# Seven half-size products in place of eight for the gate projections of a hybrid attention decoder step

### What does this kernel compute?

```python
def in_projection(h, w_in, pos):
    nq, nkv, ng, nz, dq, dkv, iq, ik, iw, dz, mg = jnp.split(h @ w_in, cuts, axis=-1)
    ...

def mixer_out(x, gate_ada, f, o_n, o_d, w_up_nsa, w_up_dsa, w_out):
    u_n = (o_n * jax.nn.silu(f['nsa_z'])) @ w_up_nsa      # f['nsa_z'] = nz, 512 columns
    u_d = (o_d * jax.nn.silu(f['dsa_z'])) @ w_up_dsa      # f['dsa_z'] = dz, 512 columns
    g_n, g_d = jnp.split(jax.nn.sigmoid(f['merge']), 2, axis=-1)   # mg, 2 x 1024 columns
    return x + gate_ada[:, None, :] * ((g_n * u_n + g_d * u_d) @ w_out)
```

### What does the change do?

For the second z job (z1) and the four mn and md jobs, a pair of tiles (256 features, 544 tokens, 1024 deep) is cut in 2 by 2 by 2 blocks of 128 features, 512 deep and 272 tokens, and multiplied with seven block products in place of eight. The four sums of weight blocks of each pair are made by GpSimd, in place in the staging slot, one quarter (512 columns) each; the four sums of blocks of h are made once, by VectorE and GpSimd, during z0, and split there by ScalarE and VectorE. A piece is now one operand of 512 columns, 14 in a job, in four half buffers: a split may start when the piece four before has been used. ScalarE copies three partial products of each pair from PSUM, and VectorE adds them to others; the last product of a pair ends in PSUM. The loads of x and of final_g, once at the start of mn0, stand at the start of ud1, since the new tiles lie in the memory of `y`.

```diff
-PIECES = [2 if k in ("un", "ud") else 4 for k, _ in JOBS]
+BY_SEVEN = [i for i, x in enumerate(JOBS) if x == ("z", 1) or x[0] in ("mn", "md")]
+N_SUMS = 4
+OPERANDS = [((0, 0), 0), ((1, 0), 1), ((0, 0), 2), ((0, 1), 0), ((1, 0), 3), ((0, 0), 4), ((1, 1), 0)]
+PIECES = [14 if i in BY_SEVEN else 2 if k in ("un", "ud") else 4 for i, (k, _) in enumerate(JOBS)]
 FIRST = [sum(PIECES[:i]) for i in range(len(JOBS) + 1)]
+HALVES = [1 if i in BY_SEVEN else 2 for i, n in enumerate(PIECES) for _ in range(n)]
+PLACE = [sum(HALVES[:n]) for n in range(len(HALVES) + 1)]
+def replaced(m):
+    return max(n for n in range(m) if PLACE[n] < PLACE[m] + HALVES[m] - 4)
+def follows(n):
+    return [m for m in range(n + 1, FIRST[-2] + 2) if replaced(m) == n]
...
+        def quarter(key, tile, half):
+            m = 64 if JOBS[key[1]][0] == "z" else P
+            blocks = 512 // m
+            v = staged(key)[:, :].rearrange("p (k n) -> p k n", n=2 * m)
+            return v[:, blocks * half:blocks * half + blocks, m * tile:m * tile + m]
+        def of_h(which, half, tokens):
+            return hT[which][:, 4 * half:4 * half + 4, 272 * tokens:272 * tokens + 272]
+        def of_whole(i):
+            return whole[:, i, :].rearrange("p (k n) -> p k n", k=4)
+        def sum_of_h(which, i):
+            return sumsT[which][:, i] if i < 3 else of_h(which, 0, 1)
+        WHOLE_AT = (0, 4, 1, 3)
+        def pair_of(job, p):
+            return 2 * BY_SEVEN.index(job) + p
+        def banks_of(p):
+            return [bank[3 * p + i][:, 0:272] for i in range(3)]
...
+            def sums(job, p, which):
+                key = ("w", job, p)
+                n = FIRST[job] + 7 * p
+                place, left, right, op, split = (((1, 0), (1, 0), (1, 1), ALU.add, None),
+                                                 ((0, 0), (1, 0), (0, 0), ALU.subtract, 0),
+                                                 ((1, 0), (1, 1), (0, 0), ALU.subtract, 1),
+                                                 ((0, 0), (0, 1), (0, 0), ALU.subtract, 2))[which]
+                if which == 0:
+                    arrived(pool, key)
+                else:
+                    pool.wait_ge(sum_made, N_SUMS * pair_of(job, p) + which)
+                    pool.wait_ge(lo_made, n + split + 1)
+                pool.tensor_tensor(quarter(key, *place), quarter(key, *left), quarter(key, *right), op).then_inc(sum_made, 1)
+            pool.wait_ge(o_copied, len(OWNERS))
+            for i, (half, tokens) in ((2, (1, 1)), (3, (1, 0))):
+                pool.tensor_tensor(of_whole(i), of_h(0, half, tokens).bitcast(F32), of_h(1, half, tokens).bitcast(F32),
+                                   ALU.add).then_inc(whole_made, 1)
+            pool.wait_ge(sumT_made, 1)
+            pool.wait_ge(whole_made, 2)
+            pool.tensor_tensor(of_whole(1), of_whole(2), of_whole(1), ALU.subtract).then_inc(whole_made, 1)
+            sums(BY_SEVEN[0], 0, 0)
+            pool.wait_ge(sumT_made, 2)
+            pool.tensor_tensor(of_whole(3), of_whole(3), of_whole(4), ALU.subtract).then_inc(whole_made, 1)
+            for job in BY_SEVEN:
+                for p in range(2):
+                    if pair_of(job, p):
+                        sums(job, p, 0)
+                    for which in range(1, N_SUMS):
+                        sums(job, p, which)
...
+            def by_seven(job):
+                g = job - G0
+                for p in range(2):
+                    n, at = FIRST[job] + 7 * p, pair_of(job, p)
+                    u, v, w = banks_of(p)
+                    def product(q, out, moving, first, last):
+                        pe.wait_ge(lo_made, n + q + 1)
+                        left = [w_part(x, n + q, 512).rearrange("p (k n) -> p k n", k=4) for x in range(2)]
+                        for k in range(4):
+                            for x, m in ((0, 0), (1, 0), (0, 1)):
+                                done = mm(out, left[x][:, k, :], moving[m][:, k, :], start=(first and k + x + m == 0),
+                                          stop=(last and k == 3 and m == 1), skip_group_check=True)
+                        done.then_inc(piece_used, 1)
+                    def turned(half, tokens):
+                        return [of_h(x, half, tokens) for x in range(2)]
+                    def summed_h(i):
+                        if not at:
+                            pe.wait_ge(sumT_lo, i + 1)
+                        return [sum_of_h(x, i) for x in range(2)]
+                    g_read(pe, g - 1, 2 * p + 1 if job - 1 in BY_SEVEN else p + 1)
+                    product(0, u, turned(0, 0), True, False)
+                    product(1, v, summed_h(0), True, False)
+                    pe.wait_ge(snapped, 3 * at + 1)
+                    product(2, u, summed_h(1), False, False)
+                    product(3, w, turned(1, 0), True, True)
+                    pe.wait_ge(snapped, 3 * at + 3)
+                    product(4, u, summed_h(2), False, False)
+                    product(5, v, turned(1, 1), False, True)
+                    pe.wait_ge(summed, 3 * at + 2)
+                    product(6, u, summed_h(3), False, True)
...
+            def high_of_sum(i):
+                act.wait_ge(sumT_made, i + 1) if i < 2 else act.wait_ge(whole_made, i + 1)
+                if i == 3:
+                    act.wait_ge(piece_used, FIRST[BY_SEVEN[0]])
+                A(sum_of_h(0, i), of_whole(WHOLE_AT[i]), ACT.Copy).then_inc(*tell(sumT_hi))
+            def oz_high(n):
+                act.wait_ge(z_mul, n + 1)
+                A(oz[0][:, n, :], oT[:, n, :], ACT.Copy).then_inc(*tell(oz_hi))
+            def by_seven(job):
+                kind = JOBS[job][0]
+                f = ACT.Silu if kind == "z" else ACT.Sigmoid
+                for p in range(2):
+                    n, at = FIRST[job] + 7 * p, pair_of(job, p)
+                    u, v, _ = banks_of(p)
+                    before_z = 4 + 2 * (at - 1) if at in (1, 2) else None
+                    def snap(q, src):
+                        act.wait_ge(piece_used, n + q + 1)
+                        if at:
+                            act.wait_ge(summed, 3 * at)
+                        own()
+                        A(partial[:, q, :], src, ACT.Copy).then_inc(*tell(snapped))
+                    def splits(q):
+                        for m in follows(n + q):
+                            split_hi(m)
+                    snap(0, u)
+                    splits(0)
+                    snap(1, v)
+                    splits(1)
+                    if before_z is not None:
+                        oz_high(before_z + 1)
+                    snap(2, u)
+                    for q in range(2, 6):
+                        splits(q)
+                    act.wait_ge(summed, 3 * at + 3)
+                    own()
+                    x = tile_of(job, 2 * p)
+                    A(x, x, f).then_inc(*tell(g_act))
+                    act.wait_ge(piece_used, n + 7)
+                    x = tile_of(job, 2 * p + 1)
+                    A(x[:, 0:272], u, f)
+                    A(x[:, 272:TOK], x[:, 272:TOK], f).then_inc(*tell(g_act))
+                    splits(6)
+                    if kind == "z":
+                        oz_high(4 + 2 * p)
...
+                if job in BY_SEVEN:
+                    by_seven(job)
+                    continue
+                if kind == "ud" and c == 1:
+                    act.wait_ge(piece_used, FIRST[job])
                     for t in range(NT):
                         src = (a["x_sample"].rearrange("s t n -> (s t) n") if t == 4
                                else a["x_prompt"][0, P * t:P * t + P])
@@ -1740,9 +1965,12 @@
                         .then_inc(in_fg, 16)
                 for t in range(4 if kind != "y" else 0):
                     if t % blocks_of(job) == 0:
-                        split_hi(FIRST[job] + t // blocks_of(job) + 2)
+                        for m in follows(FIRST[job] + t // blocks_of(job)):
+                            split_hi(m)
                     if kind == "z":
                         n = 4 * c + t
+                        if t:
+                            high_of_sum(t - 1)
                         tile_ready(act, job, t)
                         own()
                         if n >= 2:
@@ -1751,14 +1979,9 @@
                             act.wait_ge(z_copied, 1)
                         A(halves(zs[:, n % 2, :]), product(job, t) if n else halves(z_raw[:, :]), ACT.Silu)\
                             .then_inc(*tell(g_act))
-                        act.wait_ge(z_mul, n + 1)
-                        A(oz[0][:, n, :], oT[:, n, :], ACT.Copy).then_inc(*tell(oz_hi))
-                    elif kind in ("mn", "md"):
-                        tile_ready(act, job, t)
-                        own()
-                        if c == 1:
-                            act.wait_ge(g_dve, GV[g - 3] + t + 1)
```

(130 more changed lines are left out.)

2 lines of the change are left out of this document (1 added, 1 removed).

### What did one profiled run look like?

The page is one execution under the profiler, slowest core; times in us unless marked ns, Lnnn a source line. Parts: engine busy times, 40 slices in busy tenths (PEclk is TensorE's granted clock), DMA queues, the critical chain, the costliest instruction groups (busy, mean ns, idle before and its releaser), DMA issues.

```text
span 626.1 us, 12164 instructions
## 1 busy us (share of the span) xinstructions
PE 593.5 (95%) x4630; PEld 485.0 (77%) x4630; DVE 337.7 (54%) x847; ACT 248.0 (40%) x549; POOL 152.0 (24%) x196
## 2 busy tenths in 40 slices
PE   4999999998999999999999899999999999999995
PEld 1459677676686887776675678999999999998784
DVE  1327213887888655887775673443141542317873
ACT  6214243433302336755665564434223241223443
POOL 1104642341160247463463250000000000000130
PEclk9878999999899999999999999999999999999998
DMA  9936542142432454000300305427532252333003
GB/s 318 384 111 218 191 157 86 50 139 68 135 103 69 139 139 160 13 1 19 117 3 27 109 3 136 135 68 208 163 76 68 69 135 68 69 135 135 1 23 121
DMA packets 52426, 68.37 MB, mean 109 GB/s; under 512 B 5089, under 2 KB 34969, under 8 KB 52208
## 3 DMA queue, kind: packets, MB, share of 16 engines
q1 hardware_dynamic: 49744, 56.85, 29.6%
q10 hardware_dynamic: 1808, 6.31, 2.9%
q0 software_dynamic: 816, 4.43, 1.8%
HBM read 62.99 MB, written 6.66 MB: 111 GB/s over the span
## 4 chain that ended last, share of the span: by engine, by line
PE 79%; DVE 10%; ACT 2%; issue 2%; SPq 2%; DMA 2%; POOL 1%; ACTq 0%; DVEq 0%; POOLq 0%
PE psum L1153 30%; PE psum L931 7%; PE psum L933 7%; PE psum L932 7%; PE psum L1415 3%; PE psum L1338 3%; PE psum L1383 3%; PE psum L1253 3%; PE psum L1060 2%; PE psum L957 2%; DVE psum L2071 2%; DMA staging<-in_x_prompt 1%; DVE score L1995 1%; SPq L711 1%; DVE top L1994 1%
## 5 line engine op out<-in xcount | busy, mean ns | idle before, releaser
L1543 ACT ACTIVATE w_hi<-stage 128x1024 fp32r<-128x1024 f32 (+2 forms) x56 | 56.1, 1002 | 159.0 <-PE psum L1153 94.0
L1885 DVE TENSOR_TENSOR w_lo<-stage,w_hi 128x1024 fp32r<-128x1024 f32 x34 | 41.7, 1225 | 110.5 <-ACT w_hi L1543 107.3
L1153 PE MATMUL psum<-hT_hi,w_hi 128*128 128x272 f32 x368 | 76.4, 289 | 0.0
L1153 PE MATMUL psum<-hT_lo,w_hi 128*128 128x272 f32 x368 | 76.2, 288 | 0.0
L1153 PE MATMUL psum<-hT_hi,w_lo 128*128 128x272 f32 x368 | 75.9, 288 | 0.0
L931 PE MATMUL psum<-w_hi,hT_hi 128*128 128x512 f32 (+3 forms) x192 | 70.8, 369 | 0.4 <-DVE rope_b L1932 0.4
L841 POOL TENSOR_TENSOR w_lo<-stage,w_hi 128x1024 fp32r<-128x1024 f32 (+2 forms) x22 | 44.3, 2013 | 108.5 <-ACT w_hi L1543 108.5
L933 PE MATMUL psum<-w_lo,hT_hi 128*128 128x512 f32 (+3 forms) x192 | 67.8, 353 | 0.0
L932 PE MATMUL psum<-w_hi,hT_lo 128*128 128x512 f32 (+3 forms) x192 | 67.7, 353 | 0.0
L922 POOL TENSOR_TENSOR y<-y,final_g 128x512 f32<-128x512 f32 (+1 forms) x5 | 7.8, 1581 | 217.7 <-ACT merged L1773 217.7
L1153 PEld LDWEIGHTS psum<-hT_hi,w_hi 128*128 128x128 f32 x368 | 57.8, 188 | 0.4 <-DVE w_lo L1885 0.4
(11 more groups left out here) (344 smaller groups left out, 1126.8 us busy)
## 6 DMA issues: line engine op xcount, KB each, us to landing
stage<-in_w_in SPq DMA_DIRECT2D x14, 1024.0 KB, 5.3
stage<-in_w_ada SPq DMA_DIRECT2D x8, 1024.0 KB, 9.9
stage<-in_w_in SPq DMA_DIRECT2D x10, 512.0 KB, 5.2
staging<-in_x_prompt ACTq DMA_DIRECT2D x4, 512.0 KB, 5.7
cached<-in_cache_nsa_kv SPq DMA_DIRECT2D x32, 64.0 KB, 2.3
stage<-in_cache_nsa_kv SPq DMA_DIRECT2D x16, 128.0 KB, 2.1
stage<-in_state_nsa_win_kv SPq DMA_DIRECT2D x2, 1024.0 KB, 6.4
stage<-in_cache_dsa_kv SPq DMA_DIRECT2D x16, 128.0 KB, 2.1
```

Of the source, the lines that this page charges most:

```text
L1153: last = mm(out[:, h, :], left[w][:, k, P * x:P * x + P], halves(mov[m])[:, h, :], start=(k == 0 and w + m == 0), stop=(k == tiles - 1 and ...
L1543: last = A(dst, src, ACT.Copy)
L1885: last = tt(dst, src, hi.bitcast(F32), ALU.subtract)
```

### How long did it take before?

| | before |
|---|---|
| time, median of 3 runs (lowest, highest) | 627.27 us (626.59, 627.58) |
| profiled execution: its time, its span | 627.9 us, 626.1 us |
| mean granted TensorE clock | 0.983 |
| PE busy | 593.5 us (95%) |
| DVE busy | 337.7 us (54%) |
| ACT busy | 248.0 us (40%) |
| POOL busy | 152.0 us (24%) |
| L1153, from its first matmul to its last | 380.9 to 567.7 us |

### What was predicted before the run?

TensorE was taken to bound the kernel where the change acts, with no gap. 627.3 - 15.1 us of products + 8 us of waits gave 620.2, lowered to 619.5 us for overlapping waits; range 612.5 to 626.

### Did it help?

New time over old: 1.0412, so slower.

| | before | after |
|---|---|---|
| time, median of 4 runs each (lowest, highest) | 627.42 us (626.59, 627.97) | 652.28 us (649.93, 654.24) |
| ratio after to before, 95% interval | | 1.0412 (1.0386 to 1.0438) |
| profiled execution: its time, its span | 627.9, 626.1 us | 652.1, 650.3 us |
| mean granted TensorE clock | 0.983 | 0.961 |
| feature-major jobs, first matmul to the start of y0 | 187.05 us, 1488 matmuls | 214.55 us, 1368 matmuls |

The kernel is 24.9 us slower (4.1%). The two profiled executions came to the feature-major jobs at different times, 380.69 us before and 377.37 us after. The change leaves TensorE's work ahead of that point as it was, and in the profiled executions of all kernels of this document, alike up to there, it is reached between 377.4 and 382.3 us; why it varies was not looked into. Behind these jobs both need 58.4 us to the end.

The account below looks back on a forecast made before the run.

Parts of the forecast that it names:

- 120 matmuls go, at 125.6 ns each, 15.1 us: Second z job and four merge-gate jobs: each goes from 192 to 168 products, 120 fewer in all, saving 15.1 us.
- ScalarE's splits and copies take 0.6 and 0.4 us: Estimated from halved 1024-wide rows: 0.6 us a ScalarE split, 0.4 us a 272-column copy; some 6.5 us of ScalarE a pair.
- GpSimd needs 4 to 6 us for a pair: GpSimd's added work for each pair, estimated from 2.0 us for 1024 columns: 4 to 6 us.
- VectorE's split takes 0.65 us: Estimated from halved 1024-wide rows: 0.65 us a VectorE split, some 6 us of VectorE a pair.
- the added work of all engines fits beside the 10.5 us of matmuls of a pair: Per pair, 6.5 us of ScalarE, 6 us of VectorE and 4 to 6 us of GpSimd all fit in 10.5 us.
- the way to the other side: Strict ScalarE-VectorE hand-overs and GpSimd slowing VectorE's splits: ten pairs each wait 2 us more, about 640 us; slower given 0.10.
- the second z job's first pair loses about 4 us: At the first z job's end ScalarE has 6.5 us of work before the first copy, TensorE can fill 3; about 4 us stall.
- the gated tiles cost 2 us more after each pair of the second z job: Gated tiles stand in the same queue ahead of the copies after each second-z-job pair: about 2 us each, twice.
- the waits around the z jobs, forecast at 8 us in all: The stall of about 4 us and the gated tiles' 2 us, twice: together 8 us come back, of 15.1 saved.
- the eight merge-gate pairs stay on TensorE: Merge-gate jobs: added work fits in 10.5 us a pair and four half buffers give 4.5 us ahead, so TensorE should still bound.

### Why was the prediction wrong?

The forecast was 619.5 us, 7.8 us faster; measured were 652.28 us, 24.9 us slower.

The main cause: TensorE, which before never waited in this stage, now stands idle for 29.0 us of it, 21.6 of them for ScalarE's copy of a first partial product, and runs at half clock behind the longer waits, which together with the ends of bursts takes another 13.6 us. That is 42.6 us against 15.1 us saved. The copy is late because ScalarE and VectorE pass tiles to each other in a fixed order, and VectorE is busy for twice as long (67.8 to 140.7 us in the stage), 27.4 us of which is standing still beside GpSimd. With GpSimd's new operations cut to 32 columns (the sums left out) and the other engines' work unchanged in amount the kernel took 638.1 us, 14.2 us less; with the second z job put back to eight products it took 634.7 us, 17.6 us less; with both, and with ScalarE's and VectorE's work reordered behind the first ud job, 623.9 us; reordered at the second z job's end too, 621.1 us.

Step by step:

- That 120 matmuls go, at 125.6 ns each, 15.1 us: right. A merge-gate job of 168 matmuls without waits took 21.12 us, 125.7 ns each.
- That ScalarE's splits and copies take 0.6 and 0.4 us: right (0.63 and 0.40 us in the trace). That GpSimd needs 4 to 6 us for a pair: right (1.48 us a sum, four to a pair).
- That VectorE's split takes 0.65 us, and that the added work of all engines fits beside the 10.5 us of matmuls of a pair: this step failed. As a sum of busy times it held, and the four pairs of the two md jobs ran without a wait. It failed at the z jobs, where VectorE had other work with both inputs in SBUF beside GpSimd's. The split took 0.89 us in the mean, and 0.69 us once GpSimd was nearly silent; a gated product took 3.04 us for 0.72 us of work beside a GpSimd sum of 2.48 us, and ended 0.58 us after it; a product with one input in PSUM took 721 ns with and without GpSimd. The prediction added up each engine's busy time as if the engines did not touch one another, though it had named GpSimd slowing VectorE as the way to the other side, at 2 us for each of ten pairs and 640 us. The Trainium skill, page "SBUF — State Buffer", section "Who interferes with whom", says that a VectorE instruction with two SBUF inputs contends with a GpSimd instruction that reads SBUF, through a pair of ports that the two share under an exclusive lock, and that one with at most one SBUF input, outside its two-port modes, does not. By that rule, the trace agrees: the 3.04 us and the 721 ns above are its two sides. That the two would meet could be read from the new kernel before the run: three of the four weight sums of a pair are released by a VectorE split, and so start just as VectorE takes up its next operation.
- That the second z job's first pair loses about 4 us: mis-sized, and the largest miss. It lost 5.02 us for split weights and 7.74 us for the copy, after 1.6 us in the first z job. The queue was counted from the end of that job as if VectorE came to it on time. It came late, since the sums of h and GpSimd's standstill stood ahead of it. Of the 12.8 us, 6.8 were left with GpSimd cut.
- That the gated tiles cost 2 us more after each pair of the second z job: right in kind, 2.8 and 3.7 us measured. So the waits around the z jobs, forecast at 8 us in all, came to 21.7 us, with 0.84 us in the next pair among them.
- That the eight merge-gate pairs stay on TensorE: wrong above all for the pair behind the first ud job, where TensorE waited 0.66 and 6.59 us. The last two tiles of that job go from VectorE to ScalarE and back, one after the other, and ScalarE was free of them 10.0 us after the job's last matmul. The kernel before had the same tail, 9.6 us long, without any cost, as no one waited on ScalarE so early. Now the first copy is wanted after two products, 3.0 us of matmuls. The prediction looked at the splits of those pairs and not at the tail of the job ahead. Reordering that alone left the time at 652.0 us: the wait moved to the next pair.
- That lost time costs only itself: this was not a step that was written down, and it should have been. After waits of 5.0 to 7.7 us the granted clock was 0.50 to 0.53 for about 6 us of matmuls, at 226 ns each, and after waits of 2.8 and 3.7 us it was at that level for about 3.4 us. The Trainium skill, page "TensorE: Matmul & The Clock Gate", section "Wait — 56ns, not 53.3ns?", puts matmuls back to back at the number of columns over 1.2 GHz in that state, 226.7 ns for 272 columns. By that rule, the trace agrees. So 29.0 us of idle time brought 13.6 us more: about 10.7 us of slow clock, an estimate from the 24.2 us that the clock was low at 226 in place of 125.7 ns a matmul, and 2.9 us of ends of bursts.

What stays open: of the 12.1 us of matmuls saved in the fastest kernel here 6.5 us were still lost, 4.8 us of it idle. Whether the scheme gains with its sums made in full was not shown; every kernel that was faster than before had GpSimd's sums left out, and making them on another engine was not tried. Nor was the order of the queues at the second z job changed while that job went by seven products.

### What carries over to other kernels?

When an engine is never idle, work taken off it is only the first term; the second is every new point at which it waits for another engine, and the deadline there. Take the time from the last matmul of the job ahead to the end of its work on the engine waited for from the trace (here 9.6 us) and set it against that deadline (3.0 us), for the slack that the old kernel had is not shown by busy shares. Before work is given to GpSimd, ask which VectorE operations with both inputs in SBUF will run beside it, and count them as queued one behind the other; and add to each wait of TensorE of several microseconds the matmuls that follow at half clock, here 3.4 to 6 us of them behind each wait of 2.8 to 7.7 us.

### What did the runs show of the hardware?

- GpSimd's sums stretch small copies too. VectorE's copy of 128 by 32 elements from SBUF to SBUF took 0.18 us in the kernel before and 1.16 us beside a GpSimd sum, as the timelines of VectorE show for before and then for after:

```profile
493.28 0.18 DVE L2207 COPY b_ada_merged_samples<-merged 128x32 f32<-128x32 f32 x1
```

```profile
513.29 1.16 DVE L2495 COPY b_ada_merged_samples<-merged 128x32 f32<-128x32 f32 x1
```

- The standstill goes both ways: a GpSimd sum of 512 columns took 1.29 us where it ran alone and up to 2.33 us beside VectorE, and GpSimd's work on 1088 columns 3.56 us in one place and 2.48 us in another.
- Twelve matmuls in a row into one PSUM bank, each with other weights than the one before, ran at the same 125.7 ns as pairs that share weights and alternate between two banks.
